# Adding up the streams' softmax totals on VectorE ahead of TensorE, in a streaming encoder layer

**Profile.** One profiled execution on the slowest core, in us unless ns is written; L12 is line 12 of the kernel. 1 busy time (PEld: TensorE's weight loads), 2 busy tenths in 40 slices (PEclk: granted clock), 3 DMA queues, 4 the chain that ended last, 5 costly groups with the idle time before them and its releaser, 6 DMA issues.

```text
span 2085.5 us, 57350 instructions; the slowest of 8 cores (2074.4 to 2085.5 us)
## 1 busy us (share of the span) xinstructions
PE 1983.9 (95%) x16768; PEld 1244.1 (60%) x16768; DVE 1258.7 (60%) x3514; ACT 1150.9 (55%) x2435; POOL 909.0 (44%) x1561
## 2 busy tenths in 40 slices
PE   1698999999999999999999999998999999999998
PEld 1366767766766766776776776675544444444444
DVE  1687577667657658658657666765525253353576
ACT  2577767766776776785786776674610101101243
POOL 2786566566557557547557656642200000000010
PEclk9999999999999999999999999999999999999999
DMA  9974264255344436316335425522071322212022
GB/s 167 221 193 119 74 132 105 60 106 112 86 90 109 97 66 140 83 50 139 92 74 124 102 69 111 142 85 105 18 136 21 51 38 34 36 22 35 1 81 91
DMA packets 127950, 188.63 MB, mean 90 GB/s; under 512 B 13088, under 2 KB 84000, under 8 KB 127136
## 3 DMA queue, kind: packets, MB, share of 16 engines
q0 software_dynamic: 35872, 73.54, 21.1%
q1 hardware_dynamic: 91776, 111.43, 17.9%
HBM read 226.21 MB, written 32.24 MB: 124 GB/s over the span
## 4 chain that ended last, share of the span: by engine, by line
PE 83%; DVE 5%; issue 5%; ACT 3%; DMA 3%; POOL 1%; DVEq 0%; SPq 0%; ACTq 0%; POOLq 0%
PE psum L745 16%; PE psum L651 11%; PE psum L598 11%; PE psum L480 10%; PE psum L471 9%; PE psum L462 8%; PE psum L760 7%; PE psum L520 2%; DMA xt<-x_own 2%; DVE x L1333 1%; DVE tz L1357 1%; ACT tz L1011 1%; PE psum L789 1%; PE psum L610 1%; PE psum L534 1%
## 5 line engine op out<-in xcount | busy, mean ns | idle before, releaser
L906 ACT ACTIVATE PT<-psum 128x512 bf16<-128x512 f32 x1152 | 685.1, 602 | 353.1 <-PE psum L598 254.6
L651 PE MATMUL psum<-Vx,PT 128*128 128x129 bf16 x4352 | 419.8, 220 | 18.9 <-DVE U L1045 8.6
L651 PEld LDWEIGHTS psum<-Vx,PT 128*128 128x128 bf16 x4352 | 325.1, 98 | 163.9 <-issue 25.7
L598 PE MATMUL psum<-QTz,KT 128*128 128x256 bf16 x2176 | 415.1, 272 | 4.2 <-ACT PT L906 3.0
L471 PE MATMUL psum<-W,hTo 128*128 128x512 bf16 x1088 | 349.2, 382 | 9.4 <-DMA W<-w_in 9.4
L480 PE MATMUL psum<-W,hTo 128*128 128x512 bf16 x1088 | 332.2, 380 | 0.0
L745 PE MATMUL psum<-mixT,Wgu 128*128 128x512 bf16 (+1 forms) x1760 | 327.4, 347 | 0.8
L462 PE MATMUL psum<-W,hTt 128*128 128x448 bf16 x1024 | 296.2, 356 | 0.0
L996 ACT ACTIVATE sg<-psum 128x512 bf16<-128x512 f32 (+1 forms) x110 | 58.6, 533 | 400.9 <-PE psum L745 399.0
L745 PEld LDWEIGHTS psum<-mixT,Wgu 128*128 128x128 bf16 x1760 | 158.0, 98 | 170.1 <-issue 3.1
L598 PEld LDWEIGHTS psum<-QTz,KT 128*128 128x128 bf16 x2176 | 185.2, 97 | 104.3 <-issue 23.2
(11 more groups left out here) (184 smaller groups left out, 3328.3 us busy)
## 6 DMA issues: line engine op xcount, KB each, us to landing
hTt<-hT_scr SPq DMA_DIRECT2D x112, 256.0 KB, 4.0
cs<-c_cs SPq DMA_DIRECT2D x136, 144.0 KB, 3.8
W<-w_in POOLq DMA_DIRECT2D x32, 512.0 KB, 13.1
KcT<-ckT POOLq DMA_DIRECT2D x32, 512.0 KB, 6.3
Vc<-cv POOLq DMA_DIRECT2D x32, 512.0 KB, 9.3
Wgu<-w_gu POOLq DMA_DIRECT2D x22, 512.0 KB, 5.2
xt<-x_own SPq DMA_DIRECT2D x17, 512.0 KB, 6.9
v_own<-zc SPq DMA_DIRECT2D x136, 64.0 KB, 1.9
```

The costliest lines, as they stand in the source:

```text
L598: ins = pe.matmul(ps[:, c * 256:(c + 1) * 256], lhsT=KT[:, place, c, :], rhs=QTz[st.n % 2][:, :, :].rearrange("p m q -> p (m q)"), start=T ...
L651: ins = pe.matmul(po[:, m * 129:(m + 1) * 129], lhsT=p_[:, c * 256 + m * 128:c * 256 + (m + 1) * 128], rhs=V[:, place, c, 0:129], start=(u ...
L906: ins = act.activation(out=p_[:, :], in_=ps, func=AF.Exp, scale=0.125)
```

**Old kernel.**

- median of 3 runs: 2085.48 us (2083.55 to 2394.87)
- the profiled execution: 2087.05 us, span 2085.5 us
- TensorE busy: 95% of the span, 83% of the chain that ended last
- VectorE busy: 60%, 5% of that chain
- ScalarE busy: 55%, 3% of that chain
- GpSimd busy: 44%, 1% of that chain
- granted TensorE clock: 0.992 to 0.996 of full speed on the eight cores

**Task.**

```python
z = rmsnorm(x, g) @ w_in                  # q, k, v of attention and retention, gates
# running streams: 32 new frames each, 2048 cached keys, 8 heads, two softmax maps per head
s = einsum('bqhcd,bkhcd->bhcqk', qa, k_all) * A_DIM ** -0.5
p = softmax(s, axis=-1)
a = p[:, :, 0] - lam * p[:, :, 1]
o = einsum('bhqk,bkhe->bqhe', a, v_all)
# prompts: the same, masked by chunks; beside it a retention branch; then
x = x + mix @ w_o
x = x + (silu(h @ w_ff_gate) * (h @ w_ff_up)) @ w_ff_down
x = x + sigmoid(rmsnorm(x) @ w_ple_gate) * (p @ w_ple)
```

**Change tried.** For each stream's two units of cached keys, VectorE adds the eight blocks of 64 columns of PT into 64 f32 columns of OTs (one reduction per unit, at the end of the slot's VectorE work, ahead of the step's mean squares). TensorE then makes two f32 products of an all-ones matrix (one f32 word of the tile fence, read with steps of zero) with those columns, in the second unit, in place of sixteen bf16 products in both. TensorE waits for the two reductions there, and ScalarE waits for a reduction before it writes that PT tile again.

```diff
+    one_f = fence[:, 3:4]
...
-                        pe.matmul(po[:, 0:64], lhsT=Vc[s % 2][:, kb, :], rhs=p_[:, b * 64:(b + 1) * 64], start=False, stop=(kb == 15), skip_group_check=True)
-                    for b in range(8):
-                        ins = pe.matmul(po[:, 64:128], lhsT=ones[:, :], rhs=p_[:, b * 64:(b + 1) * 64], start=False, stop=(part == 2 and b == 7), skip_group_check=True)
+                        ins = pe.matmul(po[:, 0:64], lhsT=Vc[s % 2][:, kb, :], rhs=p_[:, b * 64:(b + 1) * 64], start=False, stop=(kb == 15), skip_group_check=True)
+                    if part == 2:
+                        for k in range(2):
+                            for v in tot_done.due("pe", gu - 1 + k): pe.wait_ge(tot_done.h, v)
+                            ins = pe.matmul(po[:, 64:128], lhsT=bass.AP(fence, 3, [[8, 128], [0, 128]]), rhs=OTs[:, s, k * 64:(k + 1) * 64], start=False, stop=(k == 1), skip_group_check=True)
...
+                back = UNIT[gu - 4]
+                if back[0].stream is not None and (back[0].stream or back[1]):
+                    for v in tot_done.due("act", gu - 4): act.wait_ge(tot_done.h, v)
...
+        def totals(t):
+
+            if t.step.h:
+                for v in ot_done.due("dve", t.step.h - 1): dve.wait_ge(ot_done.h, v)
+                for v in oaT_done.due("dve", t.step.h - 1): dve.wait_ge(oaT_done.h, v)
+            for k in range(2):
+                gu = t.last - 1 + k
+                for v in pt_done.due("dve", gu): dve.wait_ge(pt_done.h, v)
+                dve.tensor_reduce(out=OTs[:, t.stream, k * 64:(k + 1) * 64], in_=PT[gu % 4][:, :].rearrange("p (b q) -> p q b", b=8), axis=AX.X, op=ALU.add).then_inc(tot_done.h, tot_done.tick(gu))
...
+            if two:
+                totals(TASKS_OF[n][1])
             if 4 <= n < NSTEP + 4 and not STEPS[n - 4].samp:
                 mean_squares(n - 4)
...
+        pool.memset(one_f, 1.0)
```

More of the change, by code:

```diff
@@ L409, in emit_program @@
     z_read = {"t": t_act, "a": a_act, "b": b_act}
-    added_eps, half_set = signal("added_eps"), signal("half_set")
+    added_eps, half_set, tot_done = signal("added_eps"), signal("half_set"), signal("tot_done")
     LASTU = NUNIT - 1
```

**Effect.** Run time went up by 2.3%.

| | before | after |
|---|---|---|
| median | 2085.6 us | 2133.61 us (2132.04 to 2134.78, 4 runs) |
| ratio to before | | 1.0232, 95% interval 1.022 to 1.0245 |
| span of the slowest core in the profile | 2085.5 us | 2133.2 us |

The change makes the kernel slower by 2.3%, 48 us, or 1.5 us for each of the 32 streams. A ratio in this document compares undisturbed executions with undisturbed executions of the kernel before on the same chip; where a median lies far above what its ratio says, disturbed executions are in it.

The account below looks back on a forecast made before the run. The prediction took TensorE, 95% busy, to bound the kernel. About 7 us gained on products against 18 us of waiting for VectorE made it about 10 us slower: 2094 us, range 2078 to 2108 us.

Parts of the forecast that it names:

- the length of a reduction: On VectorE, each added reduction of 512 elements takes 0.66 us, 1.3 us per stream, 42 us in all.
- the price of an f32 product: On TensorE, each added f32 product with 64 columns takes 0.12 us; the f32 transpose of 128 columns holds it 0.11 us.
- the delay of VectorE's later work: VectorE's next-slot work, up to the retention product's copies, comes 1.3 us later, adding 0.3 us or so in some slots.
- 7 us gained: On TensorE, without waits, 14.7 us of removed products against 7.7 us of added f32 products.
- 18 us of waiting added: TensorE's wait for the totals and VectorE's later work together cost 0.55 us per stream.
- What bounds the kernel there: TensorE bounds it where the change acts: 95% busy, 83% of the chain that ended last, hardly waiting in the heads.
- Removed products: Sixteen all-ones products per stream leave TensorE: 0.23 us for eight, 0.46 us per stream, 14.7 us in all.
- Added products: Two f32 products per stream on TensorE take 0.24 us per stream, 7.7 us in all.
- The wait at the f32 products: TensorE waits for VectorE's totals about 0.6 us in some slots, less in others, perhaps 0.35 us on average.
- The range: For the whole kernel, a time between 2078 and 2108 us around the predicted 2094 us.

**Why the prediction was wrong.**

The main cause, outright: the two reductions of a stream put 1.9 us into VectorE's order just ahead of copies that TensorE waits for next, four times in each of eight heads. Those copies had only 0.5 to 1.0 us of room (worked out behind three of the four streams), and TensorE waits for the rest. With the reductions alone, TensorE waiting for none of them and doing its sixteen old products, the profiled execution took 2128.06 us, 1.9% more than the kernel before measured beside it (ratio 1.0223, 1.014 to 1.0306), and 34.7 of the 39.3 us that heads 1 to 7 lose in the change were there. Moving the same reductions behind one short instruction of VectorE, the step's squares, took the loss to 0.8% (2104.33 us).

The steps of the prediction that failed, with their share of the 40 us between the 2094 us forecast and 2134 us: the length of a reduction (22 us), the price of an f32 product (8 us), and the delay of VectorE's later work, which was taken for a small addition (about 5 us at the length that was forecast). Its own terms, 2085.5 us less 7 us gained and 18 us of waiting added, come to about 2096 us, 2 us above the forecast.

- **What bounds the kernel there.** "TensorE bounds the kernel, it is 95% busy and hardly waits" was true and led astray. TensorE was the engine that always worked, but the retention product started only 0.68 us after the VectorE copy it needs was done (676.93 to 677.61), and 0.87 and 1.15 us in the slots behind two other streams. The two engines were near balance in these slots.
- **Removed products, 14.7 us.** Right: eight products take 0.23 us between starts.
- **Added products, estimated 0.24 us per stream, a gain of about 7 us.** Wrong size, and the gain was none. A real f32 product of 64 columns takes 0.24 us, two 0.48 us per stream, against 0.46 us for what went. With the sixteen products replaced by two f32 ones of a constant, and no reductions, the kernel took 2086.93 us, ratio 0.9992. The 0.24 us per stream that were missing in the estimate are 8 us. The page "FP8 and Floating Point Precision" of the Trainium skill says, under "TensorE Precision Notes", that a true f32 product makes four passes through the array. Four passes of 64 columns at 2.4 GHz would be 0.107 us, an estimate from that page; the trace shows more than twice that, with f32 weight loads of 188 ns beside them.
- **Length of a reduction, estimated 0.66 us.** This term failed most. Measured: 1022 ns. The estimate scaled a reduction of 390 neighbouring elements; this one reads eight elements that lie 64 apart, 128 bytes, for each output. With eight neighbours in their place it took 674 ns and the kernel 2111.18 us, 22 us less than the change. The page "SBUF — State Buffer" of the Trainium skill says, in its section "Door 1: The DMA port swizzle", that accesses to the same 16-byte line run at full bandwidth and each one that crosses to a new line pays. Eight neighbouring bf16 elements are just 16 bytes; by that rule the trace agrees, 674 against 1022 ns.
- **The wait at the f32 products, estimated 0.6 us in some slots and 0.35 us on average.** Right in kind, too small. In slot 10 of head 3 TensorE waited 1.13 us: the second total came 1.96 us after VectorE had begun on the first.
- **VectorE's later work, "0.3 us or so beyond the first wait" in some slots.** This is the step that failed in its reasoning, though little in its size: with reductions of 0.67 us, nearly the length that was forecast, heads 1 to 7 lost 20.0 us, 0.71 us per stream, where the forecast's waits and the products' true price come to 0.57 us. The delay was named, but as a small addition to the wait. By itself it costs 34.7 us in heads 1 to 7, 1.24 us per stream: the two are one delay met at two places. When TensorE made its f32 products 1 us or more later, the wait moved to the retention product (21.6 us there in place of 8.3 us) and the kernel still took 2129.24 us. The reason it isn't absorbed is the chain squares on VectorE, root on GpSimd (0.9 us), merge on VectorE, copies, retention product. From the squares' start to the end of the last copy it took 4.48 us before and 4.50 us with the reductions put ahead of it.
- **The range, 2078 to 2108 us.** Its upper end has room for 0.70 us lost per stream. Heads 1 to 7 lost 39.3 us in 28 streams, 1.40 us each; for 32 streams that is 45 us, or 2130 us.

What stays open: the last 3 us, and a part of the others. Head 0 loses 2.2 to 12.3 us, depending on the core, against 5 to 6 us for each other head on core 2, while heads 1 to 7 together lose 39.2 to 39.5 us on every core; head 0's loads were not tried apart. And 0.35 us of the loss behind the second stream of a head come with a copy on GpSimd that takes 0.87 us in place of 0.36 us, for a reason that was not tried.

**What to carry to other kernels.**

Before work is moved to an engine that is 60% busy, look at the place in its order where the work will stand, and measure from there how long the next thing that the bounding engine needs from it has lain ready when it is used. Where the new work was longer than that, the rest was lost in full here, each time, and a later use of the new result didn't help. Put such work behind whatever starts a round trip over a third engine, so that it runs during the wait for the answer.

Price a moved instruction by its access pattern and its type, not by its element count alone, and price many small bf16 matmuls by their distances between starts, not by their durations: here sixteen of 64 columns were worth two in f32.

**What the runs showed of the hardware.**

- A VectorE reduction of 512 bf16 elements into 64 f32 sums takes 1022 ns with the eight addends 128 bytes apart, and 674 ns with them side by side.
- An f32 product of 128 by 128 weights with 64 columns takes 0.24 us between starts and stands in the profile as two instructions of 275 ns; a bf16 product with 64 columns takes 0.029 us (0.23 us for eight). The f32 transpose of 128 columns took 0.11 us, so that its price per column does not carry over to a product.
- In slot 9 of most heads GpSimd's scaled copy of 64x128 f32 to bf16 took 0.87 us in the kernel after and 0.36 us in the kernel before.
- The clock has no visible part in the loss: its mean grant was 0.990 to 0.994 of full speed on the eight cores after, and 0.992 to 0.996 before, and the distances between slots away from the streams did not change by more than 0.06 us.
